# First slab of a linear fed tile by tile: both rows of weight blocks multiplied with each tile as it comes

### What does this kernel compute?

```python
def layer_norm(x, g):
    xc = xf - jnp.mean(xf, axis=-1, keepdims=True)
    return xc * lax.rsqrt(jnp.mean(xc * xc, axis=-1, keepdims=True) + NORM_EPS) * g
def modulate(x, g, shift, scale):
    return rms_norm(x, g) * (1 + scale) + shift
def conv_module(h, w1, b1, dw, dw_b, norm_g, w2):
    y = h @ w1 + b1
    ...
    y = jax.nn.silu(layer_norm(y, norm_g))
    return y @ w2
def retention_mixer(hc, hx, w_in, ...):
    q, k, v, g = jnp.split(h @ w_in, ...)
    ...
def swiglu_ffn(h, w_gu, w_down):
    a, b = jnp.split(h @ w_gu, 2, axis=-1)
    return (jax.nn.silu(a) * b) @ w_down
```

### Which lines change?

A linear whose input has several ready marks, eight tiles deep and two rows wide, multiplies its first slab tile by tile, both rows in turn. For this its four pieces are rounded in the order row 0 first half, row 1 first half, row 0 second half, row 1 second half. TensorE waits for two pieces at once, and releases two at once. All later slabs stay as they were.

```diff
+        self.by_tiles = bool(ready) and len(ready) > 1 and m.kt == DT and m.mo == 2
+        if self.by_tiles:
+            k.cut[len(k.order)] = (0, 2, 1, 3)
...
+def words_of(k, p):
+    s = k.rounded[p // PARTS]
+    return k.order[s][0].words(k.cut.get(s, range(PARTS))[p % PARTS])
...
-        lo, hi = k.order[s][0].words(p % PARTS)
+        lo, hi = words_of(k, p)
...
+def pe_tiles(k, L, half):
+    pe, n = k.pe, L.n
+    for kk in range(4 * half, 4 * half + 4):
+        after(k, pe, *L.parts_from(kk))
+        for mt in range(2):
+            p = (PARTS * L.first + 2 * half + mt) % PIECES
+            c = kk % 4 * P
+            out = k.psum[:, L.bank(0) + mt * n // 512, mt * n % 512:mt * n % 512 + n]
+            first, last = (True, True) if L.nb == 2 else (mt == 0, mt == 1)
+            ins = mm3(pe, out, (k.piece_hi[p][:, c:c + P], k.piece_lo[p][:, c:c + P]), L.x(kk), kk == 0 and first, kk == DT - 1 and last)
+    return ins
+
 def pe_slab(k, L, j):
     pe, m = k.pe, k.m
-    for part in range(PARTS):
+    by = 2 if j == 0 and L.by_tiles else 1
+    for part in range(0, PARTS, by):
         p = PARTS * (L.first + j) + part
-        pe.wait_ge(m.sem("piece_lo"), p + 1)
+        pe.wait_ge(m.sem("piece_lo"), p + by)
...
-        pe_piece(k, L, j, part).then_inc(*m.up("piece_used"))
+        ins = pe_tiles(k, L, part // 2) if by == 2 else pe_piece(k, L, j, part)
+        ins.then_inc(*m.up("piece_used", by=by))
```

More of the change, by code:

```diff
@@ L216, in __init__ @@
         self.first_free = self.top
-        self.order, self.rounded, self.unrounded, self.fetched = [], [], {}, 0
+        self.order, self.rounded, self.unrounded, self.cut, self.fetched = [], [], {}, {}, 0
         self.hi_at = self.lo_at = 0
```

### What does the profiler show before the change?

How to read it: one execution, slowest core, us unless ns; L and a number is a source line. 1 busy time by engine, 2 the same in 40 slices (tenths; PEclk the granted TensorE clock), 3 DMA queues, 4 the chain that set the end, 5 groups by cost and what they waited for, 6 DMA issues and landing times.

```text
span 2675.8 us, 39208 instructions
## 1 busy us (share of the span) xinstructions
PE 2435.4 (91%) x16572; PEld 2154.2 (81%) x16572; DVE 1464.5 (55%) x2489; ACT 1152.6 (43%) x2158; POOL 78.3 (3%) x56
## 2 busy tenths in 40 slices
PE   8978999899899898989997988899999899877999
PEld 8976888788899886979995745687787689767999
DVE  7775445455565554556557995533333522535665
ACT  5542222345554554545554344332232423434554
POOL 0012222000000000000000000000000000000000
PEclk9988999999999997999998998999999899988999
DMA  6323444443254441434451201122222222403444
GB/s 251 143 79 119 179 183 175 158 158 142 103 187 160 155 172 64 157 111 174 149 190 46 89 0 48 63 80 86 109 76 91 95 95 95 157 0 112 157 169 146
DMA packets 49311, 329.38 MB, mean 123 GB/s; under 512 B 5360, under 2 KB 6512, under 8 KB 15344
## 3 DMA queue, kind: packets, MB, share of 16 engines
q1 hardware_dynamic: 46944, 320.19, 32.6%
q10 hardware_dynamic: 2192, 6.69, 0.7%
HBM read 325.80 MB, written 1.05 MB: 122 GB/s over the span
## 4 chain that ended last, share of the span: by engine, by line
PE 80%; DVE 13%; ACT 5%; issue 1%; DMA 0%; SPq 0%; ACTq 0%; DVEq 0%
PE psum L356 63%; DVE conv L2275 3%; PE psum L1470 2%; PE psum L897 2%; PE psum L1125 2%; PE psum L1114 1%; PE psum L1122 1%; DVE piece_lo L344 1%; PE psum L2365 1%; DVE norm_tiles L1568 1%; ACT piece_hi L322 1%; DVE rstd L1558 1%; PE psum L1461 1%; DVE modulated_lo L1594 1%; PE psum L903 1%
## 5 line engine op out<-in xcount | busy, mean ns | idle before, releaser
L344 DVE TENSOR_TENSOR piece_lo<-ring,piece_hi 128x512 fp32r<-128x512 f32 (+1 forms) x1100 | 715.3, 653 | 827.2 <-ACT piece_hi L322 812.7
L322 ACT ACTIVATE piece_hi<-ring 128x512 fp32r<-128x512 f32 (+1 forms) x1100 | 656.5, 599 | 931.3 <-PE psum L356 923.8
L356 PE MATMUL psum<-modulated_hi,piece_hi 128*128 128x512 f32 (+1 forms) x1152 | 403.5, 350 | 46.6 <-DVE modulated_lo L1594 31.9
L356 PE MATMUL psum<-x_hi,piece_hi 128*128 128x256 f32 x1392 | 402.6, 289 | 23.6 <-DVE x_lo L1594 17.2
L356 PE MATMUL psum<-modulated_lo,piece_hi 128*128 128x512 f32 (+1 forms) x1152 | 397.4, 345 | 0.0
L356 PE MATMUL psum<-modulated_hi,piece_lo 128*128 128x512 f32 (+1 forms) x1152 | 396.2, 344 | 0.0
L356 PE MATMUL psum<-x_hi,piece_lo 128*128 128x256 f32 x1392 | 396.0, 285 | 0.0
L356 PE MATMUL psum<-x_lo,piece_hi 128*128 128x256 f32 x1392 | 395.3, 284 | 0.0
L356 PEld LDWEIGHTS psum<-x_hi,piece_hi 128*128 128x128 f32 x1392 | 268.4, 193 | 31.0 <-issue 15.6
L356 PEld LDWEIGHTS psum<-modulated_hi,piece_hi 128*128 128x128 f32 x1152 | 219.6, 191 | 89.7 <-issue 43.8
L356 PEld LDWEIGHTS psum<-x_lo,piece_hi 128*128 128x128 f32 x1392 | 269.4, 194 | 0.7 <-issue 0.5
(11 more groups left out here) (393 smaller groups left out, 3781.3 us busy)
## 6 DMA issues: line engine op xcount, KB each, us to landing
ring<-in_w_ada SPq DMA_DIRECT2D x48, 1024.0 KB, 4.8
ring<-in_w SPq DMA_DIRECT2D x44, 1024.0 KB, 4.8
ring<-in_gu SPq DMA_DIRECT2D x44, 1024.0 KB, 4.8
ring<-in_w_ret SPq DMA_DIRECT2D x24, 1024.0 KB, 4.8
ring<-in_w_in SPq DMA_DIRECT2D x23, 1024.0 KB, 4.9
ring<-in_w SPq DMA_DIRECT2D x32, 704.0 KB, 4.0
ring<-in_down SPq DMA_DIRECT2D x32, 704.0 KB, 4.1
ring<-in_w_kv SPq DMA_DIRECT2D x16, 1024.0 KB, 4.8
```

The lines of the kernel that those rows point to most:

```text
L322: act.activation(k.piece_hi[p % PIECES][:, 0:hi - lo], k.ring[s % RING][:, lo:hi], ACT.Copy).then_inc(*m.up("piece_hi"))
L344: dve.tensor_tensor(k.piece_lo[p % PIECES][:, 0:hi - lo], k.ring[s % RING][:, lo:hi], k.piece_hi[p % PIECES][:, 0:hi - lo].bitcast(F32), A ...
L356: ins = pe.matmul(out, l, r, start=start and q == 0, stop=stop and q == 2)
```

### How fast was the old version?

| what | value |
| --- | --- |
| time, median of 3 runs | 2673.36 us (2672.71 to 2678.72) |
| profiled execution, its own time | 2677.3 us |
| its span in the trace | 2675.8 us |
| mean granted TensorE clock, share of full speed | 0.957 |
| TensorE matmul (PE) busy | 2435.4 us, 91% |
| VectorE (DVE) busy | 1464.5 us, 55% |
| ScalarE (ACT) busy | 1152.6 us, 43% |
| TensorE waits for modulated_lo of line 1594, 16 times | 31.9 us |
| TensorE waits for modulated_lo of line 1590, 5 times | 8.4 us |
| TensorE waits for x_lo of line 1594, 5 times | 17.2 us |
| TensorE waits for piece_lo of line 344, 12 times | 17.7 us |

### What was expected?

Bound by TensorE together with the normalisation feeding it. Terms of 10.5, 4.4 and 0 to 3 us sum to 15 to 18 us, 13 us taken as likely: 2660 us predicted, range 2652 to 2667.

### What happened to the run time?

Faster: a run takes 0.58% less time than it did.

The kernel after takes 2663.18 us, median of 5 runs (2659.92 to 2663.85), against 2675.92 us of the kernel before (2672.71 to 2681.82). The ratio is 0.9942, interval 0.993 to 0.9954: 0.58% faster, about 15.5 us by the ratio, 12.7 us by the medians. The profiled execution took 2663.8 us; its span is 2662.3 us (2675.8 before), its mean granted TensorE clock 0.96 (0.957).

What follows compares the result with a forecast made beforehand.

Steps and rivals of the forecast that it cites:

- The term of the gate-and-up product: Second FFN block's first slab: two blocks left behind tile 7 instead of nine, slab end 1705.9 instead of 1709.5 us, 3.5 us gained.
- The two convolution products: Same width as the gate-and-up product, so about the same gain each; 10.5 us together with that product.
- Retention's query product: From tile 7 on, 150 matmuls left instead of 171, at 0.117 us each: ends 4.4 us earlier.
- the wait that the prediction feared in general: Pieces released in pairs make the next slab's rounding late, by one ScalarE and one VectorE piece (0.599 + 0.653 us).
- The layer-norm linears: 256-column linears behind a layer norm: little gain, as ScalarE writes eight normalised tiles (3.29 us) before rounding the next slab.
- The allowance of 0 to 3 us for all others: All linears besides gate-and-up, the two convolution products and retention's query product: 0 to 3 us gained together.
- The rival, every next slab late and 2691 us: Paired release delays the next slab's rounding in 14 linears, no gain kept, about 2691 us; chance of slower 0.03.
- their 14.9: Predicted gain of four linears: 10.5 us for gate-and-up and both convolution products, 4.4 us for retention's query product.

### Why was the prediction right?

**The main cause.** Four linears whose input tiles are made for two token streams at once now have two blocks left behind the last tile instead of nine. With the changed order in these four alone the kernel took 2665.78 us, ratio 0.9952 to the kernel before (0.9939 to 0.9966), of the 0.9942 of the whole change. In the traces the four became 3.25, 1.74, 3.78 and 3.15 us shorter, 11.9 us together, and by the same amounts to 0.01 us when changed alone. The order in all other linears alone gave 0.9991 (0.9982 to 1.0). About 1.7 of the 11.9 us are clock, in retention's query product (below).

**The term of the gate-and-up product was right.** The prediction reckoned a tile every 1.50 us, blocks of 1.29 us at first and 0.70 us later, and TensorE as the limit, 3.5 us gained. Measured: the first slab takes 13.09 us from the first tile on (16.87 before), with no wait behind it, and the linear is 3.78 us shorter. The granted clock at its start was the same, 0.79 over 10.30 us before and 0.80 over 10.20 us after, so next to nothing of this gain is the clock's. How long the slow level lasts there differs between executions: with ScalarE's write moved elsewhere in the kernel and this linear's code unchanged, the clock was 0.85 over the same stretch, and the linear took 124.50 instead of 124.86 us.

**The two convolution products were taken to be alike, 3.5 us each; one was mis-sized.** The first gained 3.25 us, the second only 1.74. The step that failed is taking the second's tiles to come as slowly as the gate-and-up product's. In the kernel before (first matmul; then, from the chain, tile 7):

```profile
1627.61 0.77 PE L356 MATMUL psum<-modulated_hi,piece_hi 128*128 128x512 f32 x1 [7.09 <-DVE modulated_lo L1590]
```

```profile
1636.92 28.95 PE psum L356 x123
```

Seven tiles came in 9.31 us there and not in 10.47, so 1.16 us less was left to fill: the same sum with this row gives about 2.4 us. The clock took the rest. Stretches at the start of the second, before and after (stretch, length, busy us of PE, PEld, DVE, ACT, POOL, granted clock, DMA share, GB/s):

```profile
1627.60:1639.00 11.40, 10.06 (x30) 6.44 (x31) 9.43 (x15) 8.96 (x15) 0.00 (x0) 0.80 0.00 0
```

```profile
1626.40:1637.80 11.40, 11.40 (x38) 9.04 (x38) 9.69 (x15) 8.95 (x15) 0.00 (x0) 0.74 0.00 0
```

TensorE is busy throughout after the change, but at a mean granted clock of 0.74 instead of 0.80. The slow level (1.2 GHz, 0.43 us between matmul starts) lasts longer there. In the kernel with ScalarE's write moved, which has the same code in this place, the clock was 0.80 over 11.40 us, and the product took 35.47 instead of 36.14 us, 2.41 us less than before. So the tiles' pace accounts for about 1.1 us of what was missing and the clock of this execution for about 0.7 us.

**Retention's query product: 4.4 us predicted, 3.15 us measured.** The prediction reckoned with 150 instead of 171 matmuls behind the last tile, at 0.117 us each instead of the 0.128 us of before. The mechanism was right, with two parts: fewer blocks behind the last tile, and the full clock back sooner. When its tiles were met by filler matmuls in place of useful ones, the granted clock over the first 10.50 us was 0.80 instead of 0.50, and 171 matmuls from the last tile on took 20.23 us instead of 21.96, so 1.7 us of it is clock. What the sum left out is the next slab. TensorE's timeline in the kernel after:

```profile
2095.17 0.39 PE L366 MATMUL psum<-modulated_hi,piece_hi 128*128 128x256 f32 x1 [0.55 <-DVE modulated_lo L1621]
...
2099.55 0.38 PE L366 MATMUL psum<-modulated_hi,piece_hi 128*128 128x256 f32 x1 [0.77 <-DVE piece_lo L354]
```

The second row is slab 1's first matmul: its first piece is 0.77 us late, the wait that the prediction feared in general. The other 0.5 us of the difference are not assigned.

**That it is the clock everywhere is excluded.** With filler matmuls between the tiles of the same four linears, TensorE was as dense and nine blocks were still left; the kernel became slower, ratio 1.0029 (1.0018 to 1.0041). The filler was not free in the wide products, where it made TensorE late, so its total alone does not settle the matter. But in these products a denser engine got no more clock: over the first 10.30 us of the gate-and-up product it was 0.73 with the filler and 0.79 without.

**The layer-norm linears: little, as predicted, and for the reason given.** The prediction said that ScalarE writes eight tiles before it rounds the next slab. In the kernel after, that write (3.29 us) and a table load (1.28 us) still stand ahead of the first FFN's long run of matmuls, and TensorE waits 3.34 us for pieces there:

```profile
716.89 0.38 PE L366 MATMUL psum<-x_hi,piece_hi 128*128 128x256 f32 x1 [3.34 <-DVE piece_lo L354]
```

With the write moved behind that rounding the kernel took the same 2663.18 us, and the wait came back one slab later as 2.80 us. So the wait goes by the room of one slab of rounded pieces together with ScalarE's program, wherever the write stands in it. That the place is worth nothing is shown for the sum only: in that trace the first FFN's product was 5.3 us shorter (127.88 against 133.19), mostly by a better clock and pace, and the time was lost again in code that was the same. The Trainium skill, ScalarE: Activation LUTs, section "What ACT_TABLE_LOAD costs", puts a load at about 1.28 us, and the trace agrees (1.28 us); it adds a drain of 1.38 us, which this trace does not show: the load starts 0.02 us behind the end of the write, and ScalarE's next instruction 0.02 us behind the load:

```profile
714.09 1.28 ACT L1868 ACT_TABLE_LOAD   x1
715.39 0.20 ACT L1868 ACTIVATE eps<-eps 128x1 f32<-128x1 f32 x1
```

**The allowance of 0 to 3 us for all others held, but by a balance.** Two cross-attention query products gained 2.5 us each and the last gate-and-up product about 0.5 us by the order (it was 1.6 us shorter in the traces, but 1.2 us shorter in a kernel where its order was the old one). With the order in these others alone the kernel was only 2.2 us faster; its trace shows 2.7 us lost in the first FFN and 2.4 us between the second query product and its output product. Both go with a lower granted clock: 0.66 over 5.0 us behind the wait for pieces at the FFN, and 0.69 over 11.0 us in the other place, where it was 1.00 over 8.0 us before. Why the clock fell there in one execution and not in the other stays open, and so does whether the change brings it about.

**The rival, every next slab late and 2691 us, did not come.** It held that releasing pieces in pairs would delay the next slab in 14 linears with no gain kept, 17.5 us together. Piece waits rose from 17.7 to 27.7 us, 10 us, mostly behind the layer norms, where they gave back time that TensorE had just saved in the first slab. At the first FFN slab 1 began 10.76 us after the first matmul in both kernels, no earlier and no later.

**The total was in part luck.** The terms came to 15 to 18 us, and 13 us were forecast because some of the gain would turn into waits for pieces. The measured 12.7 us by the medians fit that, but in the four linears, 3.0 us short of their 14.9, such waits explain only 0.77 us. The second convolution product alone, with its faster tiles and lower clock, makes up 1.8 us, which the forecast did not have in mind.

### What carries over to other kernels?

Where an input arrives in tiles slower than one block takes, what counts is the work that is left behind the last tile; do per tile everything that needs it, and check that the next stage's operands are then ready as much earlier. The gain per stage is bounded by TensorE's own time for the slab at the clock that it has coming out of its wait, so read the granted clock of that stretch before the sum is made, and the pace of the tiles for each linear by itself. Where another engine's program (here ScalarE's write and table load) stands ahead of the next slab, an earlier finish becomes a wait; here moving that work by one slab moved the wait.

### What did the hardware show that was not expected?

Coming out of a wait of 7 us, 512-column matmuls start 0.43 us apart and later 0.233 us. The Trainium skill, TensorE: Matmul & The Clock Gate, section "Wait — 56ns, not 53.3ns?", gives 0.427 and 0.216 us between starts of 512-column matmuls at these two levels; the trace agrees with the slow one and is 8% above the fast one.

Behind a wait of 3.34 us the granted clock fell. Two stretches of the kernel after, the wait for pieces at the first FFN and what follows:

```profile
711.00:716.90 5.90, 2.56 (x23) 2.35 (x22) 1.15 (x3) 5.87 (x13) 0.00 (x0) 1.00 0.00 0
716.90:722.00 5.10, 5.10 (x30) 5.10 (x31) 3.19 (x6) 2.49 (x6) 0.00 (x0) 0.67 0.41 133
```

The length of the wait is not all there is to it: with the same two waits (2.8 us together) between the second cross-attention query product and its output product, the granted clock was 1.00 over 8.0 us in the kernel before and 0.69 over 11.0 us in the kernel after.

The pace of equal matmuls differed between executions at a granted clock of 1.00. In the first FFN 256-column matmuls started 0.120 us apart (median) in the profiled execution of the kernel after and 0.117 us apart before; with the order changed in all linears but the four, which has the same code in that place, they were 0.118 us apart. Over some 960 matmuls 0.003 us each is 2.9 us, so a single profile can hide or feign a gain of that size. Since the same code ran at 0.118 us in the other kernel, most of it is no cost of the change. The last gate-and-up product, with its code unchanged, ran at 0.118 us before and at 0.117 us with the four linears alone.
